# Attention probabilities turned by two transposing DMAs a slot in slots 3 to 13 of a hybrid decoder layer

## The edit

In slots 3 to 13 `pt` and both `pt_evac` are not run. The SyncE queue issues two transposing DMAs a slot instead, P[half] to PT[half], each once that half's 4 exponentials are done and the previous slot's values' product has ended. In these slots TensorE runs the values' product `pv` behind the second projection part instead of ahead of it, and VectorE runs `z_out(p-2)` ahead of `attn(p)` instead of behind it. Two semaphores used at the start are merged into others (left out below). In the FFN the first two loads of x1 rows are issued ahead of the load of `g_post_ffn`.

```diff
@@ -178,6 +178,7 @@
         s.pt_tr = sem("pt_tr")
+        s.d_pT = [sem("d_pT0"), sem("d_pT1")]
         s.attn = sem("attn")
@@ -480,7 +479,8 @@
     parts = parts_of(p)[1]
-    return (["pt0", "pt1"] + ["x0"] * (parts[0] is not None) + ["pv"] + ["x1"] * (parts[1] is not None)
+    return (["pt0", "pt1"] * (p not in PT_DMA) + ["x0"] * (parts[0] is not None)
+            + (["pv"] + ["x1"] * (parts[1] is not None))[::-1 if p in PT_DMA else 1]
             + ["s"] * (2 <= p <= 11) + ["v"] * (values_of_slot(p) is not None) + ["a"] * (norm_of_slot(p) is not None)
@@ -492,6 +492,19 @@
     return turn_bank(p, "pv") if p < NSLOT - 1 else TRB
+
+
+PT_DMA = range(3, 14)
+
+
+def pt_turns(p):
+
+    return p + 1 - sum(q <= p for q in PT_DMA)
+
+
+def pt_dmas(p):
+
+    return 16 * sum(q <= p for q in PT_DMA)
 
@@ -709,7 +722,7 @@
         pe.wait_ge(s.probs, 8 * p + 4 * half + 4)
-        wait_bank(claim(pt_bank(p, half), s.pt0_sb if half == 0 else s.pt1_sb, p + 1))
+        wait_bank(claim(pt_bank(p, half), s.pt0_sb if half == 0 else s.pt1_sb, pt_turns(p)))
         for n in range(8):
@@ -721,8 +734,12 @@
             pe.wait_ge(s.v_sb0, 1)
-        pe.wait_ge(s.pt0_sb, p + 1)
-        pe.wait_ge(s.pt1_sb, p + 1)
+        if p in PT_DMA:
+            pe.wait_ge(s.d_pT[0], pt_dmas(p))
+            pe.wait_ge(s.d_pT[1], pt_dmas(p))
+        else:
+            pe.wait_ge(s.pt0_sb, pt_turns(p))
+            pe.wait_ge(s.pt1_sb, pt_turns(p))
         wait_bank(claim(pv_bank(p), s.attn, p + 1))
@@ -899,7 +916,12 @@
 
-        if p < LATE:
+        if p in PT_DMA:
+            part(0)
+            e_tr(p - 1)
+            part(1)
+            pv(p)
+        elif p < LATE:
             pt(p, 0)
@@ -907,6 +929,7 @@
             part(1)
+        if p < LATE:
             sample(p)
@@ -996,7 +1019,10 @@
                 if p > 0 and j == 0 and i == 0:
-                    act.wait_ge(s.pt_tr, 2 * (p - 1) + half + 1)
+                    if p - 1 in PT_DMA:
+                        act.wait_ge(s.d_pT[half], pt_dmas(p - 1))
+                    else:
+                        act.wait_ge(s.pt_tr, 2 * pt_turns(p - 1) - 1 + half)
                 if p == 0 and j == 0 and i == 0:
@@ -1007,7 +1033,7 @@
     def pt_evac(p):
-        act.wait_ge(s.pt_tr, 2 * p + 2)
+        act.wait_ge(s.pt_tr, 2 * pt_turns(p))
         if p > 0:
@@ -1123,7 +1149,8 @@
         if p < LATE:
-            pt_evac(p)
+            if p not in PT_DMA:
+                pt_evac(p)
             exps(p + 1, 0, (0, 1))
@@ -1275,7 +1302,7 @@
     def pt_evac(p):
-        dve.wait_ge(s.pt_tr, 2 * p + 1)
+        dve.wait_ge(s.pt_tr, 2 * pt_turns(p) - 1)
         if p > 0:
@@ -1515,11 +1543,13 @@
                 mixT(p - 1)
+            if p in PT_DMA:
+                z_out(p - 2)
             attn(p)
                 scale_wo(7)
-            if p >= 2:
+            if p >= 2 and p not in PT_DMA:
                 z_out(p - 2)
@@ -1866,6 +1896,12 @@
 
+    def turn_p(p, half):
+
+        sp.wait_ge(s.probs, 8 * p + 4 * half + 4)
+        sp.wait_ge(s.pv, p)
+        sp.dma_start(out=t.PT[half][:], in_=t.P[half][:].rearrange("p n k -> p (n k)"), transpose=True).then_inc(s.d_pT[half], 16)
+
     def store(p):
@@ -1928,6 +1964,9 @@
     for q in range(1, NSLOT):
+        if q + 2 in PT_DMA:
+            turn_p(q + 2, 0)
+            turn_p(q + 2, 1)
         if q == 10:
@@ -2437,6 +2476,8 @@
     sp.wait_ge(s.out_p, 48)
+    load_norm(4)
+    load_norm(5)
     sp.dma_start(out=t.g_post_ffn_bc[:], in_=d.g_post_ffn.partition_broadcast(128)).then_inc(s.d_gffn, 16)
@@ -2450,7 +2491,7 @@
         for i in range(4):
-            if w < LAST:
+            if w < LAST and 4 * w + i > 1:
                 load_norm(4 * w + 4 + i)
                 load_norm(MINI)

```

More of the change, by code:

```diff
@@ L238, in build_program @@
         s.s_exp = sem("s_exp")
-        s.u0_zero = sem("u0_zero")
         s.q0_zero = sem("q0_zero")
@@ L250, in build_program @@
         s.d_gpm = sem("d_gpm")
-        s.dd0_zero = sem("dd0_zero")
         s.sum0 = sem("sum0")
@@ L692, in qk @@
         if p == 0:
-            pe.wait_ge(s.q0_zero, 3)
+            pe.wait_ge(s.q0_zero, 4)
         if B == 0:
@@ L1330, in sample @@
         if k == 0:
-            dve.wait_ge(s.dd0_zero, 1)
+            dve.wait_ge(s.p_zero, 3)
             for g in range(4):
@@ L1722, in store_rows @@
         st.out_p += 3
-    pool.memset(t.U0[:], 0.0).then_inc(s.u0_zero, 1)
+    pool.memset(t.U0[:], 0.0).then_inc(s.q0_zero, 1)
     pool.memset(t.q0z[:], 0.0).then_inc(s.q0_zero, 1)
@@ L1733, in mix_pool @@
     pool.memset(t.P[1][:], 0.0).then_inc(s.p_zero, 1)
-    pool.memset(t.dd0[:], 0.0).then_inc(s.dd0_zero, 1)
+    pool.memset(t.dd0[:], 0.0).then_inc(s.p_zero, 1)
     pool.wait_ge(s.d_win[1], 16)
@@ L1746, in block0_qk @@
                                 op=ALU.add))
-        pool.wait_ge(s.q0_zero, 2)
+        pool.wait_ge(s.q0_zero, 3)
         pool.wait_ge(s.qsc, 8)
@@ L1758, in block0_u @@
     def block0_u():
-        pool.wait_ge(s.u0_zero, 1)
+        pool.wait_ge(s.q0_zero, 1)
         pool.tensor_tensor(out=t.U0[:, :, 16:32], in0=t.raw[:, 5:9, 16:32], in1=t.fm[:, 6:10].unsqueeze(2).to_broadcast([128, 4, 16]),
```

## The computation

```python
def decoder_layer(x, ...):                       # x: 16 meta rows + 4096 prompt rows, D = 1024
    h = rms_norm(x, g_pre_mix)
    q, k, v, u = mixer_projection(h, w_in, b_in) # 8 q heads x 64, 2 kv heads x 64, 512 pooling channels
    attn = window_attention_prompt(q, k, v, sinks, slopes)   # blocks of 128 queries x 256 keys
    pool = multiscale_pool(u, 0, w_pool, pool_scale)
    mix = concatenate([rms_norm(attn, g_attn_out), rms_norm(pool, g_pool_out)]) @ w_o
    x = x + rms_norm(mix, g_post_mix)
    up = rms_norm(x, g_pre_ffn) @ w_up           # 1024 -> 5632
    x = x + rms_norm(conv_ffn(up, conv_w, conv_b, w_down), g_post_ffn)
# attention of one block and head:
    m = maximum(max(s), sink);  p = exp(s - m)
    w = p / (sum(p) + exp(sink - m));  out = w @ v
```

## The kernel as it stood

| | before |
|---|---|
| median of the runs | 1394.12 us |
| the profiled execution, own time | 1393.58 us |
| its span, slowest core (all cores) | 1392.5 us (1389.2 to 1392.5) |
| TensorE matmul busy | 1336.4 us (96%), 8554 instructions |
| VectorE busy | 953.4 us (68%) |
| ScalarE busy | 794.7 us (57%) |
| GpSimd busy | 539.8 us (39%) |
| DMA, HBM traffic over the span | 102 GB/s |

### Profiler output for the unedited kernel

The page is one execution under the profiler, slowest core; times in us unless marked ns, Lnnn a source line. Parts: engine busy times, 40 slices in busy tenths (PEclk is TensorE's granted clock), DMA queues, the critical chain, the costliest instruction groups (busy, mean ns, idle before and its releaser), DMA issues.

```text
span 1392.5 us, 27899 instructions; the slowest of 8 cores (1389.2 to 1392.5 us)
## 1 busy us (share of the span) xinstructions
PE 1336.4 (96%) x8554; PEld 683.2 (49%) x8554; DVE 953.4 (68%) x2032; ACT 794.7 (57%) x1716; POOL 539.8 (39%) x636
## 2 busy tenths in 40 slices
PE   4799999999999989999999999999999999999998
PEld 2456665555554435444544544544454454454454
DVE  3688778888887763675487388467548738837872
ACT  4679788899877542564365166256435516625631
POOL 1555554675564622332243143223223314322321
PEclk9999999999999989999999999999999999999999
DMA  8845547778768799202210310310221031023004
GB/s 268 255 126 138 121 112 157 175 166 193 160 121 164 129 196 180 47 7 61 46 16 32 76 16 16 76 30 2 62 45 16 31 76 15 17 52 50 1 18 76
DMA packets 51461, 123.39 MB, mean 89 GB/s; under 512 B 14089, under 2 KB 23527, under 8 KB 51252
## 3 DMA queue, kind: packets, MB, share of 16 engines
q0 software_dynamic: 20992, 50.77, 23.6%
q1 hardware_dynamic: 29756, 70.69, 16.1%
q10 hardware_dynamic: 568, 0.14, 0.0%
HBM read 104.52 MB, written 37.33 MB: 102 GB/s over the span
## 4 chain that ended last, share of the span: by engine, by line
PE 81%; DVE 6%; issue 5%; POOL 3%; ACT 2%; DMA 2%; DVEq 0%; POOLq 0%; SPq 0%; ACTq 0%
PE ps L551 40%; PE ps L2025 21%; PE ps L767 5%; PE ps L673 5%; PE ps L714 1%; DVE ps L1268 1%; PE ps L858 1%; ACT P L1002 1%; PE ps L2004 1%; PE ps L663 1%; POOL up_pool L1667 1%; PE ps L706 1%; DVE act_out L580 1%; DVE z L1203 1%; DMA x_in<-y_prompt 1%
## 5 line engine op out<-in xcount | busy, mean ns | idle before, releaser
L2210 DVE SCALAR_TENSOR_TENSOR act_out<-ps,cwb,act_out 128x510 f32<-128x510 f32 x672 | 461.4, 743 | 162.0 <-ACT act_out L562 159.8
L562 ACT ACTIVATE act_out<-ps,cwb 128x510 f32<-128x510 f32 x352 | 273.0, 776 | 290.4 <-PE ps L551 276.8
L597 POOL TENSOR_TENSOR act_out<-act_out 128x510 bf16<-128x510 f32 x176 | 226.3, 1288 | 416.9 <-ACT act_out L569 415.8
L551 PE MATMUL ps<-xT,W_up 128*128 128x512 bf16 x1536 | 335.6, 379 | 1.0 <-DVE act_out L580 0.6
L2025 PE MATMUL ps<-W_dn,act_out 128*128 128x512 bf16 (+1 forms) x1408 | 309.0, 379 | 0.0
L551 PEld LDWEIGHTS ps<-xT,W_up 128*128 128x128 bf16 x1536 | 149.2, 98 | 179.9 <-issue 2.7
L2025 PEld LDWEIGHTS ps<-W_dn,act_out 128*128 128x128 bf16 (+1 forms) x1408 | 149.6, 107 | 146.1 <-issue 1.2
L551 PE MATMUL ps<-xT,up_pool 128*128 128x512 bf16 x640 | 142.5, 385 | 6.6 <-DVE act_out L2210 6.6
L551 PE MATMUL ps<-xT,W_in 128*128 128x512 bf16 x640 | 139.6, 379 | 0.5 <-DVE act_out L2210 0.5
L1002 ACT ACTIVATE P<-ps,nm 128x256 bf16<-128x256 f32 (+2 forms) x264 | 119.7, 468 | 21.9 <-DVE nm L1268 21.6
L767 PE MATMUL ps<-W_o,mixT 128*128 128x512 bf16 x528 | 124.8, 380 | 3.5 <-DVE z L1203 3.4
(11 more groups left out here) (228 smaller groups left out, 1522.1 us busy)
## 6 DMA issues: line engine op xcount, KB each, us to landing
z<-xp POOLq DMA_DIRECT2D x32, 512.0 KB, 6.0
y_prompt<-z SPq DMA_DIRECT2D x32, 512.0 KB, 3.9
act_out<-xp SPq DMA_DIRECT2D x31, 512.0 KB, 5.3
x_in<-y_prompt SPq DMA_DIRECT2D x28, 512.0 KB, 4.4
y_prompt<-z POOLq DMA_DIRECT2D x24, 512.0 KB, 5.9
W_up<-w_up POOLq DMA_DIRECT2D x16, 384.0 KB, 6.2
W_dn<-w_down POOLq DMA_DIRECT2D x2, 2816.0 KB, 38.2
W_up<-w_in SPq DMA_DIRECT2D x8, 640.0 KB, 15.4
```

The costliest lines, as they stand in the source:

```text
L551: ins = pe.matmul(out=bank(t, bk), lhsT=up_weights(t, hv, j, c), rhs=t.x1nT[:, c, :], start=(c == 0), stop=(c == 7))
L562: act.activation(out=cc_of(t, k, hv)[:, 0:WOUT], in_=bank(t, up_bank(k, hv))[:, 2:512], func=AF.Identity, bias=t.cwb[:, ch, 3:4], scale=t. ...
L597: pool.tensor_tensor(out=t.a_sb[:, j, 0:WOUT], in0=cc_of(t, k, 0)[:, 0:WOUT], in1=cc_of(t, k, 1)[:, 0:WOUT], op=ALU.mult).then_inc(s.a_mul, 1)
L2210: dve.scalar_tensor_tensor(out=c, in0=bank(t, up_bank(k, hv))[:, i:i + WOUT], scalar=t.cwb[:, hv * NJ + j, i:i + 1], in1=c, op0=ALU.mult, ...
```

## Forecast, written ahead of the run

The prediction took TensorE to bound both the rewritten slots and the FFN behind them. From 1394.1 us it took off 11 us for the removed transposes and added 2 us for waits: 1385 us, range 1380 to 1397 us.

## Measured

Slower: a run takes 2.0% more time than it did.

| | before | after |
|---|---|---|
| median of all runs | 1395.14 us (10 runs) | 1425.38 us (11 runs) |
| ratio after to before | | 1.0196, 95% interval 1.0176 to 1.0215 (about +27 us) |
| profiled execution, own time | 1393.58 us | 1421.38 us |
| its spans by core | 1389.2 to 1392.5 us | 1411.2 to 1420.3 us |

The account below looks back on a forecast made before the run.

Parts of the forecast that it names:

- Nothing for the x1 loads: First FFN window: issuing the x1 loads earlier was priced at no gain, as they are not needed until late in it.
- passes a shift on unchanged: FFN behind the slots: bound by TensorE too, so time won or lost ahead of it reaches the end unchanged.
- A slot is as long as TensorE's work in it: Rewritten slots: TensorE has no slack, so only work taken off it, or a wait put before it, moves the end.
- 10 to 12 us won: Eleven rewritten slots: taking 16 transposes a slot off TensorE wins 0.9 to 1.1 us each, with the turn-around ahead.
- given back 2 us: Rewritten slots: 2 us set against the gain for slots where the values' product or its followers wait.
- should just fit: A slot's second transposing DMA, 256 KB, has 5.8 us between the last exponential and the values' product at about 137.1 us.
- The strongest way to the other side: Transposes land 10 us after issue; TensorE stands 4.2 us in each of 11 slots: about 1429 us. Over 2% slower: 0.08.

## Review

### Why the prediction was wrong

The forecast was 1385 us (range 1380 to 1397), 9 us faster; measured was about 27 us slower (ratio 1.0196). The main cause is the step I gave nothing for: issuing the first two loads of x1 rows (the FFN's input) earlier. That alone, on the kernel before, cost 1.49% (21 us), as TensorE then stood for the down projection's weights W_dn; the transposing DMAs with their new order alone cost 0.81% (11 us).

- **"Nothing for the x1 loads, which are not needed until late in the first FFN window."** Wrong, and not by size. The wait for these rows was real (6.0 to 7.3 us of TensorE on each core) and the move took it away. But behind it lay the load of W_dn, whose second half lands 45 to 48 us after its issue. In the kernel before, the wait happened to hold back both TensorE and the copies of the decode caches until that load was nearly through. Without it the copies, queued behind an x1 load that follows TensorE's progress, started about 36 instead of 43 to 45 us after W_dn's second half was issued, that half needed 62 to 66 us, and TensorE stood 22.7 to 27.1 us. With the copies issued one window later the wait shrank to 6.9 to 11.4 us and 14 us came back. On the kernel before, the earlier x1 loads with the later copies still gained nothing (ratio 1.0016): TensorE waited 7.8 to 11.7 us for W_dn in place of the old wait.
- **The FFN behind "passes a shift on unchanged".** Wrong: its first window had a race between a weight load and the work, and what was won ahead of it changed who won.
- **"A slot is as long as TensorE's work in it", 10 to 12 us won.** Half wrong. Full busy time was read as sole bound. TensorE's work did fall, from 99.6 to 93.7 us in 100 us of these slots, but the slots stayed as long (100.3 and 100.0 us for eight, measured with the x1 loads in their old place on a core without a late transpose). TensorE now waits for VectorE's and ScalarE's results. Part of the reason is the new order, the values' product behind the second projection: alone, with TensorE still turning the probabilities, it cost 0.41% (5.7 us), and made ScalarE stand 14.6 us in all for the attention output from 97 to 210 us, 2.0 us before. I had given back 2 us for waits of the product and of what follows it; that term was too small. Taking the transposes off TensorE was then worth 4.8 us in eight slots (104.8 to 100.0 us), where 0.9 to 1.1 us a slot would be 7 to 9. No run has the transposing DMAs in the old order, so what they would win there stays open.
- **The second transpose "should just fit" in 5.8 us.** True of the median (3.6 to 5.0 us by core), wrong at the tail: on five of the eight cores the slowest of the 22 transposing DMAs landed 12 to 14 us after issue, a slot grew by up to 6.7 us, and one late core is enough for the metric.
- **Not seen:** the transposes are in order in a queue with other work. Eight small DMAs of the decode rows stood behind a transpose that waits for its slot's last probabilities; slot 12 grew by 3.8 to 5.1 us, as VectorE waited 4.0 to 5.5 us for them on every core. With these eight between the two transposes that wait was gone on every core.
- **The strongest way to the other side** had 1429 us, close to what came, but through transposes that land 10 us after their issue in all eleven slots. That did not happen; the number is near by chance.

What stays open: why some transposes land so late. In the profiled executions of the four kernels with transposing DMAs the cores changed, but the slot often did not: on ten of 32 cores it was slot 3, the first, whose slower transpose then took 11.6 to 14.7 us, and on the other 22 that transpose still took 6.4 to 7.8 us. Its two are issued from 87 to 95 us, the first of them some 3 to 4 us behind the load of the cached values, which took 6.4 to 8.0 us to land in the changed kernel. The accumulating load beside a late transpose was late too, 10.6 to 14.2 us on the five cores of the changed kernel; on core 3 the two were issued at 115.0 and 115.1 us and took 14.2 and 14.1 us. Before, none took more than 6.9 us from 95 to 225 us. No run isolated the cause.

### What to carry to other kernels

An engine at full busy time is not proof that its work alone sets the length of a stage: before taking work off it, follow the next loop over the other engines, and price what comes behind an operation that is moved back, not just the slack ahead of it. A wait that is removed uncovers the next one, so look up what else is in flight there: the landing time of every load that is due just behind, and the bulk copies whose issue is tied to the same progress. Work that nobody waits for (cache copies) belongs where no weight load is in flight, and work added to an in-order queue delays all that stands behind its waits.

### What the runs showed of the hardware

- In the changed kernel a transposing DMA of 256 KB between SBUF buffers landed 3.0 us after its issue at best, 3.6 to 5.0 us in the median by core and 14.1 us at worst, with 1.2 us of the issuing queue for most. A plain store of 512 KB to DRAM landed after 3.0 us in the median in the same slots (core 3). The 22 of them added 23,230 packets for 5.74 MB, about 250 bytes each. With the x1 loads in their old place the DMA share from 97 to 197 us rose from 0.51 to 0.55 before to 0.77 to 0.90 over the cores, on two of them (0.82 and 0.90) for only 46 GB/s more. The Trainium skill's page "Advanced Engine Details and Errata", section "X-Bar Transpose (TRN2)", has it that "TRN2 transpose DMAs are as fast as regular DMAs". From issue to landing that did not hold here (4.6 us for 256 KB against 3.0 us for 512 KB, medians of core 3), and the measurement decides.
- A load of 2.8 MB that had taken 46 us to land took 62 us when 2.8 MB of DRAM to DRAM copies, all issued within 2.5 us by another engine, joined it 36 us after its issue. With the copies issued one FFN window later it took 46 to 50 us.
- When TensorE had stood for 23.5 us the granted clock was 0.50 (the 1.2 GHz level), and it averaged 0.78 over the first 10 us of work; a group of 44 matmuls took 12.43 in place of 9.66 us. Before the change, behind a stand of 6.64 us, the clock was 0.50 too (509 to 512 us), and 48 matmuls took 13.45 in place of 10.52 us. So a wait costs more than its own length.
